# Sums of squares in fours, a half-block wait and a reordered start in an eight-core encoder block

**Profiler page.** One profiled execution on the slowest core, in us unless ns is written; L12 is line 12 of the kernel. 1 busy time (PEld: TensorE's weight loads), 2 busy tenths in 40 slices (PEclk: granted clock), 3 DMA queues, 4 the chain that ended last, 5 costly groups with the idle time before them and its releaser, 6 DMA issues.

```text
span 2667.5 us, 37575 instructions; the slowest of 8 cores (2646.9 to 2667.5 us)
## 1 busy us (share of the span) xinstructions
PE 2466.5 (92%) x13064; PEld 1122.3 (42%) x13064; DVE 1200.3 (45%) x2207; ACT 997.5 (37%) x1457; POOL 235.5 (9%) x206
## 2 busy tenths in 40 slices
PE   3786787798999999999999999999999999999997
PEld 1343333343444444444444444444444444444443
DVE  2662362372444644354444644364434644363324
ACT  4533332241532444242523444252523344223443
POOL 0000000010301003000301012000301011000030
PEclk8778889898999999999999999999999999999999
DMA  8969999559466445644465445644465436423342
GB/s 253 308 204 211 208 172 185 166 151 226 138 188 208 139 148 177 199 174 157 142 200 198 145 147 178 197 172 160 150 201 182 154 131 200 173 105 119 135 168 104
DMA packets 103029, 465.23 MB, mean 174 GB/s; under 512 B 11584, under 2 KB 11968, under 8 KB 70848
## 3 DMA queue, kind: packets, MB, share of 16 engines
q1 hardware_dynamic: 72144, 379.33, 43.1%
q0 software_dynamic: 8096, 24.77, 7.2%
q10 hardware_dynamic: 22608, 58.73, 6.5%
HBM read 445.62 MB, written 58.72 MB: 189 GB/s over the span
## 4 chain that ended last, share of the span: by engine, by line
PE 84%; DMA 9%; DVE 3%; ACT 2%; issue 1%; SPq 0%; ACTq 0%; DVEq 0%; POOLq 0%
PE psum L434 43%; PE psum L447 20%; PE psum L415 8%; DMA sb_wslots<-wscratch 5%; PE psum L544 4%; DMA sb_hT<-wpack 3%; PE psum L560 2%; PE psum L403 2%; PE psum L463 1%; PE psum L465 1%; DMA sb_wslots<-wpack 1%; DVE sb_R L1378 1%; ACT sb_wslots L1014 1%; DMA wscratch<-sb_wslots 1%; PE psum L590 0%
## 5 line engine op out<-in xcount | busy, mean ns | idle before, releaser
L434 PE MATMUL psum<-sb_hnF,sb_wslots 128*128 128x512 bf16 x5632 | 1296.0, 387 | 66.5 <-DMA sb_wslots<-wscratch 39.2
L434 PEld LDWEIGHTS psum<-sb_hnF,sb_wslots 128*128 128x128 bf16 x5632 | 552.9, 99 | 747.2 <-issue 141.3
L447 PE MATMUL psum<-sb_hid,sb_wslots 128*128 128x512 bf16 x2816 | 624.5, 384 | 28.9 <-DMA sb_wslots<-wscratch 15.7
L1378 DVE TENSOR_TENSOR sb_hid<-sb_silu_t,psum 128x512 bf16<-128x512 f32 x352 | 241.8, 687 | 797.8 <-PE psum L434 673.8
L447 PEld LDWEIGHTS psum<-sb_hid,sb_wslots 128*128 128x128 bf16 x2816 | 277.2, 99 | 371.4 <-issue 49.4
L917 ACT ACTIVATE sb_silu_t<-psum 128x512 f32<-128x512 f32 x352 | 210.1, 597 | 404.8 <-PE psum L434 381.8
L895 ACT ACTIVATE sb_sqF<-sb_hT 128x512 bf16<-128x512 f32 x200 | 122.2, 626 | 591.7 <-DVE sb_hT L1424 588.2
L1424 DVE SCALAR_TENSOR_TENSOR sb_hT<-psum,sb_hT 128x512 f32<-128x512 f32 x128 | 88.5, 691 | 454.5 <-PE psum L447 454.5
L2040 POOL TENSOR_TENSOR sb_R<-sb_R,sb_rstdE 128x512 f32<-128x512 f32 x56 | 81.1, 1448 | 1105.6 <-DVE sb_R L1614 1105.6
L415 PE MATMUL psum<-sb_hnM,sb_wslots 128*128 128x512 bf16 x744 | 167.9, 379 | 0.6 <-ACT sb_R L951 0.4
L544 PE MATMUL psum<-sb_yT,sb_wslots 128*128 128x512 bf16 x512 | 115.7, 379 | 3.7 <-DMA sb_wslots<-wscratch 3.7
(11 more groups left out here) (136 smaller groups left out, 1711.7 us busy)
## 6 DMA issues: line engine op xcount, KB each, us to landing
sb_wslots<-wscratch SPq DMA_DIRECT2D x211, 1024.0 KB, 5.8
sb_wslots<-wscratch SPq DMA_DIRECT2D x112, 704.0 KB, 4.9
sb_yT<-x SPq DMA_DIRECT2D x112, 256.0 KB, 6.5
sb_hT<-wpack SPq DMA_DIRECT2D x17, 1024.0 KB, 15.9
sb_hT<-x ACTq DMA_DIRECT2D x64, 256.0 KB, 5.2
out<-sb_hT ACTq DMA_DIRECT2D x64, 256.0 KB, 4.3
wscratch<-wpack POOLq DMA_DIRECT2D x15, 1024.0 KB, 35.7
wscratch<-sb_wslots ACTq DMA_DIRECT2D x13, 1024.0 KB, 11.2
```

Of the source, the lines that this page charges most:

```text
L434: ins = pe.matmul(up_bank(m, second), lhsT=slot_of(blk)[:, o:o + 128], rhs=hnF[:, k, :], start=k == 0, stop=k == 7)
L447: ins = pe.matmul(dn_bank(dt_), lhsT=slot_of(blk)[:, k * 128:(k + 1) * 128], rhs=hid[:, k, :], start=k == 0, stop=k == NM - 1)
L1378: return dve.tensor_tensor(out=o, in0=a, in1=b, op=op)
```

**Starting point.**

- time, median of 3 runs: 2663.35 us (2656.96 to 2722.51)
- the profiled execution's own time: 2669.08 us
- span of the slowest core in it, core 1: 2667.5 us
- spans of the 8 cores: 2646.9 to 2667.5 us
- TensorE matmul (PE) busy: 2466.5 us, 92%
- VectorE (DVE), ScalarE (ACT), GpSimd (POOL) busy: 1200.3, 997.5, 235.5 us
- chain that ended last: PE 84%, DMA 9%, DVE 3%, ACT 2%
- moved by DMA: 465.23 MB, mean 174 GB/s

**Computes.**

```python
def rmsnorm(x, g):
    return x * lax.rsqrt(jnp.mean(x * x, axis=-1, keepdims=True) + EPS) * g

h = h + 0.5 * swiglu(rmsnorm(h, ffn1_norm), w1, w3, w2)          # first network
z = rmsnorm(h, mix_norm) @ w_in
y_ssm = s5_mixer(z[..., :512], ...)                               # state space: exp, sin, cos of its parameters
y_pool = pool_mixer(z[..., 512:], ...)
h = h + concat(rmsnorm(y_ssm), rmsnorm(y_pool)) @ w_out
h = h + 0.5 * swiglu(rmsnorm(h, ffn2_norm), v1, v3, v2)          # second network
gate = sigmoid(rmsnorm(h, ple_gate_norm) @ w_ple_gate)
h = h + gate * rmsnorm(p @ w_ple_proj, ple_norm)
out = rmsnorm(h, final_norm)
```

**Change tried.** Four things are done. (1) `add_pair` on VectorE adds a second time at every odd pair, so that a sum of 8 chunks leaves two matmuls where four were (38 sums: `mix`, `ple`, `f2` and `e` of eight windows, `x` of six). (2) At the start ScalarE casts the first staged half ahead of the first norm's root, and takes both sines behind that root, ahead of the next casts; they were in the prologue, behind four casts. VectorE makes both angles in one go. TensorE waits for a half of a staged up block at a time, no longer for the whole. (3) GpSimd's casts into the copy begin at matmul group 28 and not 44, in other steps, and those of `gate0` and `gate1` move behind the `f2_dn` casts of the second network's first window. (4) On SyncE's queue the ring of x chunks is split behind `f1_dn4` to `f1_dn7`, and the staged halves of `win` come behind the requests for the first network's blocks `f1_up0` and `f1_up1` of the second window, no longer ahead of them. `UPS` is 11, so `cast_in` keeps the eight blocks that it had, and `keep` holds the two lines that stood in `ffn`. Cut: the calls renamed from `add_up_pairs` to `add_up_fours`, and those two lines.

```diff
...
@@ -402,13 +403,12 @@
             def add_up(src, k, n):
                 return pe.matmul(psum[:, 7, :], lhsT=onesb[:], rhs=src[:, k, :], start=k == 0, stop=k == n - 1)
 
-            def add_up_pairs(key, src, done, n0):
+            def add_up_fours(key, src, done, n0):
                 begin_sum(key)
-                for j in range(4):
-                    pe.wait_ge(done, n0 + j + 1)
-                    ins = add_up(src, 2 * j, 7)
-                    if j == 3:
-                        ins.then_inc(s_full, 1)
+                for j in range(2):
+                    pe.wait_ge(done, n0 + 2 * j + 2)
+                    ins = add_up(src, 4 * j, 5)
+                ins.then_inc(s_full, 1)
 
             def product(key, lhs, rhs, n):
                 for k in range(n):
@@ -420,7 +420,9 @@
                 for m in range(NM):
                     next(side, None)
                     blk = ("f%d_up%d" % (f, m // 2), w)
-                    if m % 2 == 0:
+                    if blk in direct_nr:
+                        pe.wait_ge(cast_done, 2 * direct_nr[blk] + 1 + m % 2)
+                    elif m % 2 == 0:
                         pe.wait_ge(*loaded(blk))
                     for second in range(2):
                         if m >= 2:
...
@@ -911,6 +919,9 @@
                 q = fq[(w, f)]
                 for m in range(NM):
                     next(side, None)
+                    blk = ("f%d_up%d" % (f, m // 2), w)
+                    if m % 2 == 0 and blk in cast_in:
+                        keep(blk)
                     act.wait_ge(*up_full(q, m, 0))
                     if NM * q + m >= 2:
                         act.wait_ge(hid_done, NM * q + m - 1)
@@ -919,8 +930,7 @@
                     next(side, None)
                     blk = ("f%d_dn%d" % (f, dt_), w)
                     if blk in cast_in:
-                        act.wait_ge(*loaded(blk))
-                        act.dma_start(out=scratch[BPOS[blk[0]], :, 0:SIZE[blk[0]]], in_=slot_of(blk)[:, 0:SIZE[blk[0]]]).then_inc(w_cast[BPOS[blk[0]]], 16)
+                        keep(blk)
                     act.wait_ge(d_done, 8 * q + dt_ + 1)
                     square(sqF[:, dt_, :], hT[:, w % 2, dt_, :], d_sq)
                 for _ in side:
@@ -1023,10 +1033,6 @@
 
 
             def prologue():
-                act.wait_ge(pro_dve, 2)
-                act.activation(out=S(4), in_=S(30), func=AF.Sin, bias=-math.pi, scale=2 * math.pi).then_inc(pro_act, 1)
-                act.wait_ge(pro_dve, 3)
-                act.activation(out=S(5), in_=S(30), func=AF.Sin, bias=-math.pi, scale=2 * math.pi).then_inc(pro_act, 1)
 
                 for s in range(27):
                     if s < 20:
@@ -1343,9 +1349,14 @@
             for k in range(8):
                 act.wait_ge(x_back[k], 16)
                 square(sqF[:, k, :], hT[:, 0, k, :], x_sq)
+            cast(0, 0)
             root(("x", 0), rstdF, rt_F, 1.0 / D)
-            for t in range(4):
-                cast(t // 2, t % 2)
+            for n, col in ((2, 30), (3, 36)):
+                act.wait_ge(pro_dve, n)
+                act.activation(out=S(2 + n), in_=S(col), func=AF.Sin, bias=-math.pi, scale=2 * math.pi).then_inc(pro_act, 1)
+            cast(0, 1)
+            cast(1, 0)
+            cast(1, 1)
             ffn(0, 1, prologue())
             ffn(1, 1, front_back(0))
             for i in range(LAST - 1):
@@ -1388,7 +1399,13 @@
 
             def add_pair(src, j, done):
 
-                tt(src[:, 2 * j, :], src[:, 2 * j, :], src[:, 2 * j + 1, :], ALU.add).then_inc(done, 1)
+                c = 2 * j
+                ins = tt(src[:, c, :], src[:, c, :], src[:, c + 1, :], ALU.add)
+                if j % 2 == 0:
+                    ins.then_inc(done, 1)
+                else:
+                    step(ins)
+                    tt(src[:, c - 2, :], src[:, c - 2, :], src[:, c, :], ALU.add).then_inc(done, 1)
 
             def last_pair(w, f):
 
@@ -1429,8 +1446,6 @@
                     pass
 
             def prologue():
-                dve.wait_ge(pro_act, 5)
-                angle(0.25)
                 dve.wait_ge(pro_act, 6)
                 a_r, a_i = pw[:, 1, 0, :], pw[:, 1, 1, :]
                 step(tt(a_r, S(3), S(5), ALU.mult))
@@ -1984,15 +1999,16 @@
             tt(S(2), aim, S(0), ALU.mult).then_inc(pro_dve, 1)
             dve.wait_ge(pro_dve, 1)
 
-            def angle(extra):
-                step(ts(S(30), S(2), 1.0 / (2 * math.pi), 8.5 + extra, ALU.mult, ALU.add))
-                step(dve.tensor_copy(out=smi, in_=S(30)))
+            def angle(turn, extra):
+                step(ts(turn, S(2), 1.0 / (2 * math.pi), 8.5 + extra, ALU.mult, ALU.add))
+                step(dve.tensor_copy(out=smi, in_=turn))
                 step(dve.tensor_copy(out=S(31), in_=smi))
-                step(tt(S(30), S(30), S(31), ALU.subtract))
-                step(ts(S(31), S(30), 0.0, None, ALU.is_lt))
-                tt(S(30), S(30), S(31), ALU.add).then_inc(pro_dve, 1)
-
-            angle(0.0)
+                step(tt(turn, turn, S(31), ALU.subtract))
+                step(ts(S(31), turn, 0.0, None, ALU.is_lt))
+                tt(turn, turn, S(31), ALU.add).then_inc(pro_dve, 1)
+
+            angle(S(30), 0.0)
+            angle(S(36), 0.25)
             for k in range(8):
                 if k == 0:
                     dve.wait_ge(rt_F, 1)
@@ -2065,16 +2081,17 @@
                                in_=wpack[BPOS[name], :, :, 0:half]).then_inc(w_fill[cast_in.index(key)], 16)
 
             pool.wait_ge(const_in, 128)
-            pool.wait_ge(f_full, 44)
+            pool.wait_ge(f_full, 28)
             pool.dma_start(out=wpool[:], in_=wpool_d).then_inc(wpool_in, 16)
-            casts_behind((45, "glu"), (48, "wout0"), (50, "wout1"), (52, "f2_up0"), *[(52 + 4 * j, "f2_up%d" % j) for j in range(1, 11)],
-                         (97, "proj"), (100, "gate0"), (103, "gate1"))
+            casts_behind((29, "glu"), (34, "wout0"), (39, "wout1"), (44, "f2_up0"), (48, "f2_up1"),
+                         *[(50 + 4 * j, "f2_up%d" % j) for j in range(2, UPS)], (98, "proj"))
             for i in range(LAST - 1):
                 load_p(i)
                 x_squares(i + 2)
                 if i == 0:
                     for key in cast_in:
                         cast_to_slot(key)
+                    cast("gate0", "gate1")
                 add_embedding(i)
             load_p(LAST - 1)
             add_embedding(LAST - 1)
@@ -2137,12 +2154,15 @@
                     key = loads[n]
                     load(key)
                     if (f, w) == (1, 0):
-                        if key[0] in ("f1_up1", "f1_up4", "f1_up7", "f1_dn7"):
-                            ring(1, ("f1_up1", "f1_up4", "f1_up7", "f1_dn7").index(key[0]), 0, 1, 2, 3)
-                        if key[0] == "f1_dn7":
-                            for h in range(2):
-                                stage_half(("win_ssm", 0), h)
-                            stage_half(("win_pool", 0), 0)
+                        if key[0] in ("f1_up1", "f1_up4", "f1_up7"):
+                            ring(1, ("f1_up1", "f1_up4", "f1_up7").index(key[0]), 0, 1, 2, 3)
+                        elif key[0] in ("f1_dn4", "f1_dn5", "f1_dn6", "f1_dn7"):
+                            ring(1, 3, int(key[0][5:]) - 4)
+                    elif key == ("f1_up0", 1):
+                        stage_half(("win_ssm", 0), 0)
+                        stage_half(("win_ssm", 0), 1)
+                    elif key == ("f1_up1", 1):
+                        stage_half(("win_pool", 0), 0)
                     elif key == ("win_ssm", 0):
                         stage_half(("win_pool", 0), 1)
                     elif xw is not None:
```

More of the change, by code:

```diff
@@ L22 @@
 NSLOT = 4
+UPS = 11
 SLOT = 4096
@@ L193, in build_program @@
     direct_nr = {key: b for b, key in enumerate(direct)}
-    cast_in = [("f2_dn%d" % d, 0) for d in range(8)]
+    cast_in = [("f2_up%d" % j, 0) for j in range(UPS, 11)] + [("f2_dn%d" % d, 0) for d in range(8)]
     slot_level, level = {}, [0] * NSLOT
@@ L499, in sum_ple @@
             def sum_ple(v):
-                add_up_pairs(("ple", v), sqF, ffn_pair, 4 * fq[(v, 2)])
+                add_up_fours(("ple", v), sqF, ffn_pair, 4 * fq[(v, 2)])
             def ple_gate(v, m):
@@ L547, in sum_mixed @@
             def sum_mixed(w):
-                add_up_pairs(("f2", w), sqM, pair_done, pair_nr[("f2", w)])
+                add_up_fours(("f2", w), sqM, pair_done, pair_nr[("f2", w)])
             def sum_mix(w):
-                add_up_pairs(("mix", w), sqF, ffn_pair, 4 * fq[(w, 1)])
+                add_up_fours(("mix", w), sqF, ffn_pair, 4 * fq[(w, 1)])
             def ssm_in(w, s):
@@ L602, in sum_x @@
                 if xw > 1:
-                    add_up_pairs(("x", xw), sqF, pair_done, pair_nr[("x", xw)])
+                    add_up_fours(("x", xw), sqF, pair_done, pair_nr[("x", xw)])
                     return
@@ L618, in sum_embed @@
```

(6 more changed lines are left out.)

**Forecast.** The prediction took weights to bound the kernel up to about 500 us and TensorE after that. Credits of 16, 22, 14 and 4 us summed to 56: 2663 less 56 is 2607 us, range 2580 to 2645.

**Effect.** Run time went down by 0.86%.

The changed kernel took 2637.99 us (median of 5 runs, 2632.8 to 2647.7) where the kernel before took 2663.35; the ratio is 0.9914, with a 95% interval from 0.9886 to 0.9942. By the ratio it is 23 us less (2663.35 times 0.0086), by the medians 25, where the prediction had 56 us less. The measured time lies in the stated range of 2580 to 2645 us, but the size was missed by more than half. The profiled execution took 2635.22 us, with a span of 2633.7 us on its slowest core, core 4.

The account below looks back on a forecast made before the run.

Parts of the forecast that it names:

- What bounds the kernel: Whole run: TensorE sets the time from about 500 us; before that the kernel waits for weights.
- 22 us for asking for the second window's first blocks ahead of three staged float32 halves of `win`: Second window's start, SyncE's queue: reordered requests take most of the 26.5 us copy wait away; 22 us credited.
- 16 us for 76 matmuls of 0.215 us: 38 sums on TensorE: two matmuls fewer each, all on the path, adds falling to VectorE; 16 us credited.
- TensorE has next to no slack: Sums on TensorE: the reason given for the 76 removed matmuls lying on the path, 16 us in all.
- 14 us for casts out of the crowded stretch: 390 to 500 us: later gate casts and earlier other casts unload it; 14 of TensorE's 33.5 idle us credited.
- 4 us at the start, for a cast ahead of the first norm's root: Kernel start: the first cast waits behind the root from 22.84 to 26.77 us; moving it ahead saves about 4 us.
- The path to a slower kernel: Early casts delay first network's down blocks, late gate casts SyncE's queue: 20 us each, 2690 us; slower by over 2%: 0.04.
- The sum: Whole kernel: the credits add to 56 us, so 2663 less 56 gives 2607 us.

**Why the prediction was right in direction and wrong in size.**

The main cause of the outcome is the schedule of GpSimd's float32-to-bf16 casts. Put alone into the kernel before they gave a ratio of 0.9925 (0.9892 to 0.9958), which is 20 us; all of the change without them gave 0.9999 (0.9972 to 1.0025), nothing. Together it was 0.9914, 23 us. Up to 500 us the DMA engines set the time, and what counted was how much of their idle time ahead of the crowded stretch was put to use. With the casts alone their share from 130 to 200 us rose from 0.64 to 0.97. From 230 to 280 us GpSimd's queue then took 10.8% of the engines and no longer 46.1%, and SyncE's queue moved 10.42 MB and not 5.92. From 280 to 500 us the DMA share fell from 0.94 to 0.82, with TensorE at work for 193.58 us there and no longer for 175.07.

Point by point:

- *What bounds the kernel*: weights up to 500 us, TensorE behind it. Right. The marks show the whole gain made by the first window's second network (31 us at its first product).
- *22 us for asking for the second window's first blocks ahead of three staged float32 halves of `win`.* This is the step that failed most. The longest wait, 26.5 us, was put down to the 3 MB of staging, and taken for time that goes once its request moves up in the queue. But GpSimd's casts held 46.1% of the engines while that block was under way, nearly as much as all of SyncE's queue (48.8%), and moving the request left them there (47.5%). Without the new cast schedule the second window did begin 20.8 us sooner (263.3 against 284.1 us), but at its eleventh product 3.4 us of that were left: the 26.5 us had become 25.0 in three waits. With the queue's old order put back into the changed kernel the ratio was 0.9916 (0.9883 to 0.9949), against 0.9914, which leaves room for some 10 us and none for 22. Where the DMA engines were busy throughout, this reordering mostly chose which matmul waits.
- *16 us for 76 matmuls of 0.215 us.* Sized wrongly by a factor of six. Behind 700 us 13.8 us of matmuls went, and the waits at the sums grew from 8.0 to 18.0 us and from 1.4 to 2.5, which leaves 2.7. With sums of pairs put back the ratio was 0.9907 (0.9870 to 0.9944). "TensorE has next to no slack" was right: from 700 to 2250 us the kernel before never waits at a sum, and there each window did become 1.2 us shorter (297.7 to 296.5 us) of the 2.15 us credited. What the term left out is where the second add stands. At 0.42 us on VectorE it comes behind the last pair's add, and the sum for the embedding's norm now waits 0.93 us for the two in each window; in the last three networks these waits cost more than the matmuls gave (481.0 us became 484.6). What the six sums ahead of 700 us gave was not separated. At 242 us the kernel before ran three matmuls of a sum and then waited 9.66 us for the fourth's operand: taking two of such three out can bring nothing.
- *14 us for casts out of the crowded stretch.* The mechanism was right and the size too small, 20 us against 14. The early start carried it: with GpSimd's first casts back at group 44 the ratio rose from 0.9914 to 0.9957, with the gate casts alone put back it was 0.9884 (0.9837 to 0.9931), no loss that can be told. With the gates moved TensorE waited 6.2 us less for the second network's first block (median of the cores) and 3.0 us more for its down blocks.
- *4 us at the start, for a cast ahead of the first norm's root.* The first cast came 3.2 us sooner and the first product 8, and nothing of it was left at the end of the first network: its last residual add came at 254.3 us with the whole change and at 245.5 without the new casts, against 244.2. That mark scatters by some 7 us between executions, so the size of this loss is open.
- *The path to a slower kernel*, early casts that take DMA time from the first network's down blocks, is there in small: TensorE's wait for their casts was 16.6 us. It was repaid at once, since the second window began 21.5 us sooner than before (262.6 against 284.1). The late gate casts that were to hold up SyncE's queue show in no wait: from 520 to 800 us TensorE waited for no bf16 copy. The price of this path does not add up as written: two losses of 20 us beside credits of 56 give 2647 us and not 2690.
- *The sum* added four credits as if they were independent. The 22 and the 14 us both hang on DMA engines that were busy throughout: all of the change but the casts, the new order in it, gave nothing, the casts alone 20 us, everything 23. That the time lies within the range owes to a range that reaches 38 us above the likeliest time; three of the four terms came to little or nothing.

The Trainium skill, in "DMA: Bandwidth & Descriptors", section "Queues, rings and completion order", says that each DMA engine takes turns between the queues that have work, a packet at a time. The traces fit it: standing ahead in SyncE's queue got no block the engines for itself; with all of the change but the casts the 1 MB block asked for ahead of the staged halves took 32.3 us to land, where the profile's median for such loads over the whole run is 5 to 6 us. No run here isolated the arbitration.

Not tried: the early start of the casts apart from their new steps, an order of requests that keeps the staged halves behind more than two blocks, and the sines, the first cast and the half-block waits by themselves.

**What to carry to other kernels.**

Where the DMA engines are busy throughout a stretch, price a change there by the DMA work that it moves out of it, and look for idle DMA time ahead of it. Before a wait is put down to one queue, look at what share of the engines each queue has in that stretch: here a reordered request only turned one wait of 26.5 us into three of 25.0 in all, while another queue had half of the engines. Credits that hang on the same busy resource are not added. Before matmuls are taken out of a reduction, look whether TensorE waits for the reduction's last operand. Where it does, those ahead of the last one are free already; where it does not, they can be saved, but work put behind the last operand takes part of the saving back.

**What the runs showed of the hardware.**

Casting DMAs were dear in engine time here. The profile page of the changed kernel lists for each queue the packets, MB and the share of 16 engines' span, GpSimd's (software) queue being mostly casts to bf16, counted by the MB of that list:

```profile
q1 hardware_dynamic: 72144, 379.33, 44.0%
q0 software_dynamic: 8096, 24.77, 7.3%
```

By those shares of the 2633.7 us span a MB on GpSimd's queue took all 16 engines 7.8 us (0.073 times 2633.7 by 24.77), one on SyncE's 3.05 us (0.44 times 2633.7 by 379.33). Part of that gap is the crowd, since GpSimd's queue works mostly where the engines are busy: from 230 to 280 us in the kernel before it is 7.5 us a MB (0.461 times 50 by 3.08) against 4.1 (0.488 times 50 by 5.92). The casts that start early (`glu`, `wout0`, `wout1`, `f2_up0`, `f2_up1`, 4.5 MB written if a block is the profile page's 1024 KB and `glu` half of one) are then 35 us of engine time. That is an estimate; beside it stands the gain of 20 us with the casts alone.

VectorE's add of two bf16 chunks is short, and VectorE was no limit as a whole (47% busy after the change); what counted was where the add stands. The profile's group after has 60 more of them than the kernel before (the other 16 of the 76 are on another tile), 0.42 us each:

```profile
L1389 DVE TENSOR_TENSOR sb_sqF<-sb_sqF 128x512 bf16<-128x512 bf16 x180 | 74.5, 420 | 46.3 <-ACT sb_sqF L897 36.5
```
